# Expert weights loaded as one 8 KB run of DRAM per partition, with strided transposes to match

### What does this kernel compute?

```python
def ec_moe(h, w_router, w_gate, w_up, w_down):
    ...
    cap = CAPACITY_FACTOR * S // N_EXPERTS
    aff = jax.nn.softmax((h @ w_router).astype(jnp.float32), axis=-1)
    vals, idx = lax.top_k(aff.transpose(0, 2, 1), cap)
    bidx = jnp.arange(B)[:, None, None]
    xg = h[bidx, idx]
    g = jnp.einsum('becd,edf->becf', xg, w_gate)
    u = jnp.einsum('becd,edf->becf', xg, w_up)
    o = jnp.einsum('becf,efd->becd', jax.nn.silu(g) * u, w_down)
    o = o * vals[..., None].astype(h.dtype)
    return jnp.zeros_like(h).at[bidx, idx].add(o)
```

### What does the change do?

A unit's rows are dealt to the partitions another way. Before, partition p of chunk k got row k * 128 + p of the unit, so a partition's 8 KB came from four rows of 2 KB (gate, up) or two of 4 KB (down), far apart. Now partition p gets rows 4p to 4p+3 (or 2p and 2p+1), which are 8 KB in a row in DRAM. The embedding's weights (`what >= 6`) stay as they were. So that the summed index agrees, chunk c of unit u now needs the columns u * 512 + 4q + c (q from 0 to 127) of the gathered rows, and for the down matrix the columns u * 256 + 2q + c of the inner activations: the transposes read every fourth or every second number.

```diff
@@ -1712,8 +1712,8 @@
             e = turn if (u == what) else NE - 1
             part = self.weights[what // 2][e, (what % 2) * chunks * P:(what % 2 + 1) * chunks * P, :]
-        engine.dma_start(self.view(self.ring, m % self.RING, chunks),
-                         part.rearrange("(k p) n -> p k n", p=P)).then_inc(self.raw_in[m % self.RING], 16)
+        rows = part.rearrange("(k p) n -> p k n", p=P) if what >= 6 else part.rearrange("(p k) n -> p k n", p=P)
+        engine.dma_start(self.view(self.ring, m % self.RING, chunks), rows).then_inc(self.raw_in[m % self.RING], 16)
@@ -1983,8 +1983,9 @@
             def columns(e):
                 pe.wait_ge(gathered, e * 16 + 16)
+                of_unit = xg[:, :].rearrange("t (u q c) -> t u c q", u=2, c=4)
                 for k in range(KC):
-                    last = pe.transpose(xp[:, k * P:(k + 1) * P], xg[:, k * P:(k + 1) * P], ident[:, :])
+                    last = pe.transpose(xp[:, k * P:(k + 1) * P], of_unit[:, k // 4, k % 4, :], ident[:, :])
                 last.then_inc(xp_ready, 1)
@@ -2007,8 +2008,9 @@
             def a_columns(e):
                 pe.wait_ge(a_ready, e + 1)
+                of_unit = a[:, :].rearrange("t (u q c) -> t u c q", u=2, c=2)
                 for k in range(FC):
-                    last = pe.transpose(ap_[:, k * P:(k + 1) * P], a[:, k * P:(k + 1) * P], ident[:, :])
+                    last = pe.transpose(ap_[:, k * P:(k + 1) * P], of_unit[:, k // 2, k % 2, :], ident[:, :])
                 last.then_inc(ap_ready, 1)
```

### What did one profiled run look like?

The page is one execution under the profiler, slowest core; times in us unless marked ns, Lnnn a source line. Parts: engine busy times, 40 slices in busy tenths (PEclk is TensorE's granted clock), DMA queues, the critical chain, the costliest instruction groups (busy, mean ns, idle before and its releaser), DMA issues. The chain is left out here.

```text
span 1192.5 us, 15834 instructions
## 1 busy us (share of the span) xinstructions
PE 1044.4 (88%) x5483; PEld 875.3 (73%) x5483; DVE 732.3 (61%) x1159; ACT 713.5 (60%) x1237; POOL 214.5 (18%) x544
## 2 busy tenths in 40 slices
PE   7999997668999999993999857489999999875997
PEld 5898896456878888872878645378888877764885
DVE  5355555347676777763444358168988887863454
ACT  7566656257776777754422225257887867773575
POOL 3633442040202111000000036002212111110000
PEclk9999999679999999995989959699999999996999
DMA  8201100100000000007442259659999999986222
GB/s 286 93 27 32 32 10 10 35 29 1 1 1 19 1 18 1 18 1 264 162 141 94 84 210 404 214 210 349 382 368 364 384 367 381 367 300 212 88 71 89
DMA packets 78937, 182.38 MB, mean 153 GB/s; under 512 B 7902, under 2 KB 18153, under 8 KB 78866
## 3 DMA queue, kind: packets, MB, share of 16 engines
q1 hardware_dynamic: 71648, 160.39, 36.6%
q0 software_dynamic: 4608, 16.78, 5.5%
q10 hardware_dynamic: 2610, 4.30, 1.0%
HBM read 152.07 MB, written 31.47 MB: 154 GB/s over the span
## 5 line engine op out<-in xcount | busy, mean ns | idle before, releaser
L2135 DVE TENSOR_TENSOR ex_w_lo<-ex_raw,ex_w_hi 128x2048 fp32r<-128x2048 f32 x91 | 205.2, 2287 | 43.9 <-ACT ex_w_hi L2060 43.9
L2060 ACT ACTIVATE ex_w_hi<-ex_raw 128x2048 fp32r<-128x2048 f32 x91 | 171.2, 1912 | 40.1 <-DMA ex_raw<-in_w_e_up_dram 15.3
L1290 ACT ACTIVATE la_pt_hi<-la_turned 128x512 fp32r<-128x512 f32 x128 | 70.9, 596 | 49.6 <-PE la_turned L1172 48.7
L1426 DVE TENSOR_TENSOR la_pt_lo<-la_turned,la_pt_hi 128x512 fp32r<-128x512 f32 x128 | 82.5, 685 | 27.8 <-ACT la_pt_hi L1290 27.2
L1418 DVE TENSOR_REDUCE la_mx<-la_score 128x1 f32<-128x1024 f32 x64 | 77.7, 1214 | 4.2 <-PE la_score L1163 4.2
L1282 ACT ACTIVATE la_probs<-la_score,la_nm 128x1024 f32<-128x1024 f32 x64 | 71.6, 1118 | 8.1 <-DVE la_nm L1420 8.0
L1172 PE MATMUL la_turned<-ident,la_probs 128*128 128x128 f32 x512 | 70.6, 277 | 5.3 <-DVE la_qk_lo L1413 3.2
L1172 PEld LDWEIGHTS la_turned<-ident,la_probs 128*128 128x128 f32 x512 | 59.3, 144 | 17.3 <-DVE la_qk_lo L1413 6.7
L559 PE MATMUL mx_prod<-mx_w_hi,mx_xT_hi 128*128 128x512 f32 (+2 forms) x192 | 69.9, 364 | 0.0
L1970 POOL DMA_INDIRECT x_acc<-ex_o,tokens x16 | 39.3, 2454 | 165.1 <-ACT ex_o L2080 165.1
L560 PE MATMUL mx_prod<-mx_w_lo,mx_xT_hi 128*128 128x512 f32 (+2 forms) x192 | 66.7, 347 | 0.0
(11 more groups left out here) (324 smaller groups left out, 2888.0 us busy)
## 6 DMA issues: line engine op xcount, KB each, us to landing
ex_raw<-in_w_e_gate_dram SPq DMA_DIRECT2D x32, 1024.0 KB, 18.1
ex_raw<-in_w_e_up_dram SPq DMA_DIRECT2D x32, 1024.0 KB, 17.6
ex_raw<-in_w_e_down_dram SPq DMA_DIRECT2D x32, 1024.0 KB, 16.0
mx_rows<-in_x_dram SPq DMA_DIRECT2D x8, 512.0 KB, 3.9
oq_rows<-y SPq DMA_DIRECT2D x8, 512.0 KB, 6.2
oq_w_raw<-in_w_out_dram SPq DMA_DIRECT2D x16, 256.0 KB, 9.4
op_res<-in_x_dram SPq DMA_DIRECT2D x8, 512.0 KB, 4.6
x_acc<-op_xo SPq DMA_DIRECT2D x8, 512.0 KB, 2.8
```

Source lines behind the costliest of these rows:

```text
L1290: act.activation(pt_hi[:, g % 2, 4 * b:4 * b + 4, j * P:(j + 1) * P], bank(u, b, last)[:, :].rearrange("p (k q) -> p k q", k=4), ACT.Copy) ...
L1426: dve.tensor_tensor(here(pt_lo), bank(u, b, last)[:, :].rearrange("p (k q) -> p k q", k=4), view32(here(pt_hi)), ALU.subtract).then_inc(lo ...
L2060: act.activation(w_hi[:, u, :], slots.raw(u, e), ACT.Copy).then_inc(hi_ready[u], 1)
L2135: dve.tensor_tensor(w_lo[:, u, :], slots.raw(u, e), view32(w_hi[:, u, :]), ALU.subtract).then_inc(lo_ready[u], 1)
```

### What were the times without the change?

| | |
|---|---|
| time, median of 3 | 1186.06 us (1184.97 to 1190.98) |
| profiled execution | 1194.21 us, its span 1192.5 us |
| busy: TensorE matmul / weight load | 1044.4 us (88%) / 875.3 us (73%) |
| busy: VectorE / ScalarE / GpSimd | 732.3 / 713.5 / 214.5 us |
| packets of DMA queue q1, which carries the weights | 71648 for 160.39 MB |
| unit loads, issue to landing (median) | gate 18.1 us, up 17.6 us, down 16.0 us |
| GpSimd's gathers and scatters (queue q0) | 16.78 MB in 4608 packets |
| first and last split of an expert unit by ScalarE in the expert stage | 753.2 us, 1056.2 us |

### Faster or slower?

The kernel now needs 0.8% less time.

| | before | after |
|---|---|---|
| time, median of 7 | 1189.05 us (1184.97 to 1190.98) | 1180.43 us (1178.06 to 1182.93) |
| profiled execution, its span | 1194.21 us, 1192.5 us | 1180.78 us, 1179.0 us |
| packets of queue q1, which carries the weights, for 160.39 MB | 71648 | 42976 |

The ratio of after to before is 0.992, with a 95% interval of 0.9903 to 0.9936.

The account below looks back on a forecast made before the run. Taking TensorE, then weights on full DMA engines, as the expert stage's bound, it estimated 9 us from faster weights, part lost to gathers and scatters: 7 us gained from 1186, strided loads unchanged, giving 1179 us, between 1170 and 1192.

Parts of the forecast that it names:

- That TensorE sets the pace of the expert stage at first, and the weights only from about 950 us on: Expert stage, 753 to 1077 us: TensorE limits at first, 17.7 us per expert; later the weights do, 19.6 us per expert.
- That larger packets bring the weights 4% faster, 0.6 us per expert: Expert weight loads: 8 KB packets gain an estimated 4%, 0.6 us per expert, 9 us over 15 experts.
- 409 GB/s on small packets: Weight loads with hardly anything else under way: small packets already reach 409 GB/s, so not much can be left.
- That TensorE's stall of 9.1 us is the most that can be had, and that 7 us come: TensorE's wait for the last low part: most of the gain comes from its 9.1 us, the maximum there; 7 us counted.
- its loss on gathers and scatters that queue beside larger packets: DMA queues in the expert stage: 4 KB gather and scatter packets queue beside larger ones, losing part of the 9 us.
- That the strided weight loads of the transposes keep their time: Transposes on TensorE: 128 loads with 16-byte step and 64 with 8 stay at 146 and 139 ns.
- The strongest way to a slower kernel: Transposes on TensorE: the 16-byte step doubles 128 loads, adding 19 us, ending at 1198 us; chance of slower 0.18.
- The other way to no gain: Weight loads on full DMA engines: packet size is worth nothing, time stays at 1186 us; chance of the same 0.26.

### Why was the prediction right, and where its terms were off?

The main cause: a DMA packet costs a fixed time, about 12.4 ns, beside its bytes, and the 8 KB runs cut the number of packets of the queue that carries the weights from 71648 to 42976. On full DMA engines the traffic went from 369 to 391 GB/s (810 to 950 us), the prefetched weights lasted to the end of the expert stage, and TensorE's wait of 9.1 us in all for the low part of a unit (what the split leaves beside the rounded numbers) went. With the same rows on the same partitions but moved in 2 KB packets, the wait was 9.7 us and the kernel took 1196.3 us; in 4 KB packets, 2.0 us and 1183.7 us; in 8 KB packets, none and 1180.4 us. The traces' records of single packets agree: 87.9, 163.2 and 314.1 ns for 2, 4 and 8 KB.

**That TensorE sets the pace of the expert stage at first, and the weights only from about 950 us on: held.** TensorE was busy for all of 880 to 950 us before, and for 95.85 of 105 us from 950 on, with the DMA engines full in both. The gain came out of the second stretch, where TensorE was then busy for 103.47 us.

**That larger packets bring the weights 4% faster, 0.6 us per expert: too small.** The argument was that 409 GB/s on small packets, with hardly anything else under way, left little to gain. That stretch (720 to 730 us) did gain 4%, to 426 GB/s. In the stretch that matters, beside gathers and scatters, the weights gained 7%: 43.16 MB in 140 us became 46.25 MB. Per expert of 7.34 MB, 369 and 391 GB/s are 19.9 and 18.8 us, so 1.1 us. Over 15 experts that would be 16 us and not 9, but TensorE became the limit before all of it could count. Better than a share of the best rate would have been a price per packet: 2 KB and 4 KB packets were both in the trace of before, at 87.8 and 163.4 ns.

**That TensorE's stall of 9.1 us is the most that can be had, and that 7 us come: right in size, with terms that were not in it.** The expert stage gained 11.7 us, more than the 9.1 us of TensorE's wait. 0.9 us lie ahead of the first down product, 0.5 us behind the last, and 10.3 us between them. The first two count for little: between the kernel before and the one with the strided transposes alone, whose packets are the same, they differ by 0.6 and 2.2 us. The 10.3 us are 1.2 us more than the wait. Three things in the traces make it up. Each of the six waits put the next matmul off by some 0.2 us more than TensorE's idle time, 10.4 us in all for 9.1. The granted clock of before was 0.51 from 1055.4 to 1058.8 us, which is the lower level, 1.2 GHz, right after the last of these waits (1.85 us); eight matmuls there start 0.43 us apart instead of 0.23, which is 1.6 us. It was 1.00 there after. And the strided transposes took 1.6 us back. That the waits brought the clock down is not shown: with the strides alone TensorE waited 7.9 us in all and the clock stayed at 1.00. Outside the stage, 2.1 us were lost in routing, where the stores of the rows of the gated embedding (`ple`) landed in 7.8 us instead of 6.5. The prediction put its loss on gathers and scatters that queue beside larger packets. They did land later (8.5 and 11.8 us instead of 7.5 and 10.6, from 810 to 950 us), but TensorE did not wait for them there; the loss that shows is beside these stores. 11.7 less 2.1 is 9.6 us, and the medians show 8.6. That the total came so near has luck in it: a gain per expert that was nearly twice the predicted one was capped by TensorE, what came beyond the wait and what routing lost were in no term, and the kernel before, 1186.1 us in the three runs that the prediction started from, has a median of 1189.1 in seven.

**Why the whole stall went although the DMA engines stayed short.** TensorE needs an expert every 17.8 us and 391 GB/s bring one every 18.8. Before, an expert was short by 19.9 less 17.7, 2.2 us, and the first wait for weights stood at 957 us, 9.7 experts after 785: the ring filled ahead was worth about 21 us, as an estimate. Short by 1.0 us, fifteen experts use 15 of them. With 4 KB packets (382 GB/s, 19.2 us) the 21 us last for fifteen experts, to 1052 us; its two waits, 2.0 us, stood at 1027 and 1044 us. With 2 KB packets (364 GB/s, 20.2 us) they last to about 941 us; its first wait stood at 957. So the estimate has the order right and is off by up to 25 us. The lead is argued from these numbers; no ring of another size was run.

**That the strided weight loads of the transposes keep their time: wrong, and it hardly mattered.** They went from 139 and 141 ns to 204 and 209. The strongest way to a slower kernel, 19 us for loads twice as long, was thus half right about the loads and wrong about the path: eight transposes with loads 68 ns longer each took 0.86 instead of 0.79 us, so most of a load lay beside matmuls. Over the whole stage the strides cost TensorE 1.6 us. With the strided transposes alone the kernel took 1189.9 us beside 1190.2, and with the 8 KB runs alone 1182.1. The Trainium skill (SBUF — State Buffer, Door 1: The DMA port swizzle) says that reads within one 16-byte line go at full speed, that each step to a new line costs, and that fp32 can be strided for free up to 4 numbers. Here neither a step of 4 numbers (209 ns) nor one of 2, which finds two of its numbers in each line (204 ns), was free, and the measurement decides.

**The other way to no gain, that packet size is worth nothing on full engines: refuted.** With the same rows on the same partitions, packets of 2, 4 and 8 KB brought 364, 382 and 391 GB/s from 810 to 950 us, at a DMA share of 1.02 to 1.04.

### What carries over to other kernels?

Full DMA engines are not a bound on bytes alone: count the packets, price them (here 12.4 ns each beside 75.7 ns per 2048 bytes), and see whether the rows that a partition needs can be made neighbours in DRAM by permuting the summed index on both sides of a product. A prefetched ring hides a small shortfall for a while, so a few per cent of rate can remove a whole stall; once TensorE is the limit (here busy for 103.47 of 105 us), more than that should bring little. Look also at what else moves during the transfers: stores on the path can take longer beside larger packets.

### What did the runs show of the hardware that was not expected?

- A strided fp32 stationary operand loads in 204 ns (every second number) or 209 ns (every fourth) instead of 139 to 141 ns, but a chain of eight transposes grows by only 0.07 us.
- A DMA packet of 2, 4 or 8 KB took 87.9, 163.2 and 314.1 ns on its engine, in whatever order and from wherever in DRAM it came here.
- Beside weights in 8 KB packets a 512 KB store took 7.8 to 8.1 us to land, beside 4 KB packets 7.0 us, and beside 2 KB packets 6.3 us. That an engine takes turns between its queues by packet would explain it; this is argued and not shown.
- SyncE's issue of a unit took 1235 to 2798 ns in the median and up to 8952 ns before, and 328 ns after (up to 572). The DMA engines were full in both, so the longer issue did not hold the rate down. That it comes from a queue backing up is argued and not shown.
